# Waiting for the bank of a score tile ahead of the value products

**Profile.** One profiled execution on the slowest core, in us unless ns is written; L12 is line 12 of the kernel. 1 busy time (PEld: TensorE's weight loads), 2 busy tenths in 40 slices (PEclk: granted clock), 3 DMA queues, 4 the chain that ended last, 5 costly groups with the idle time before them and its releaser, 6 DMA issues. The chain is left out here.

```text
span 1567.2 us, 22136 instructions
## 1 busy us (share of the span) xinstructions
PE 1532.4 (98%) x9018; PEld 1288.9 (82%) x9018; DVE 824.6 (53%) x1405; ACT 723.4 (46%) x1402; POOL 317.8 (20%) x270
## 2 busy tenths in 40 slices
PE   7999998999999999999999999999999999999999
PEld 6888887998898887888888888668887888888887
DVE  5346556556435755745234443668956544244442
ACT  4346545455654544544124443567844443134431
POOL 0000142001430001344013431032001433024420
PEclk9999999999999999999999999999999999999999
DMA  6212112323220103233223332110022333223331
GB/s 234 75 41 88 54 55 89 129 68 108 78 89 27 39 1 108 82 107 119 90 79 102 100 111 75 48 44 14 16 66 81 105 97 122 80 81 98 114 111 41
DMA packets 37462, 128.07 MB, mean 82 GB/s; under 512 B 4192, under 2 KB 8944, under 8 KB 37360
## 3 DMA queue, kind: packets, MB, share of 16 engines
q1 hardware_dynamic: 37360, 126.65, 24.9%
HBM read 124.54 MB, written 2.10 MB: 81 GB/s over the span
## 5 line engine op out<-in xcount | busy, mean ns | idle before, releaser
L321 PE MATMUL bank<-hhi,whi 128*128 128x512 f32 (+2 forms) x1064 | 418.3, 393 | 2.8 <-ACT hhi L1936 1.8
L323 PE MATMUL bank<-hhi,wlo 128*128 128x512 f32 (+2 forms) x1064 | 414.4, 390 | 0.0
L322 PE MATMUL bank<-hlo,whi 128*128 128x512 f32 (+2 forms) x1064 | 414.2, 389 | 0.0
L312 DVE TENSOR_TENSOR wlo<-wstage,whi 128x1024 fp32r<-128x1024 f32 (+9 forms) x250 | 278.6, 1117 | 112.2 <-ACT whi L302 111.8
L302 ACT CAST whi<-wstage 128x1024 fp32r<-128x1024 f32 (+9 forms) x250 | 236.1, 949 | 135.6 <-PE bank L323 131.7
L2421 DVE SCALAR_TENSOR_TENSOR cr<-bank,vc,cr 128x511 f32<-128x511 f32 (+1 forms) x168 | 125.9, 749 | 217.1 <-ACT cr L2360 214.1
L321 PEld LDWEIGHTS bank<-hhi,whi 128*128 128x128 f32 (+2 forms) x1064 | 198.7, 187 | 49.3 <-ACT hhi L1936 4.3
L323 PEld LDWEIGHTS bank<-hhi,wlo 128*128 128x128 f32 (+2 forms) x1064 | 198.6, 187 | 43.2
L322 PEld LDWEIGHTS bank<-hlo,whi 128*128 128x128 f32 (+2 forms) x1064 | 198.7, 187 | 41.7 <-issue 0.5
L2360 ACT ACTIVATE cr<-bank,vc 128x512 f32<-128x512 f32 x84 | 65.5, 780 | 248.5 <-PE bank L323 246.1
L2466 POOL TENSOR_TENSOR cr<-cr,cr 128x512 f32<-128x512 f32 x44 | 94.4, 2146 | 315.4 <-DVE cr L2421 280.7
(11 more groups left out here) (412 smaller groups left out, 2298.5 us busy)
## 6 DMA issues: line engine op xcount, KB each, us to landing
wstage<-in_wts SPq DMA_DIRECT2D x147, 512.0 KB, 3.5
wstage<-in_wts SPq DMA_DIRECT2D x32, 704.0 KB, 4.0
wstage<-in_wts SPq DMA_DIRECT2D x14, 768.0 KB, 4.3
xT<-in_x SPq DMA_DIRECT2D x4, 512.0 KB, 5.3
xt<-in_x SPq DMA_DIRECT2D x4, 512.0 KB, 5.9
out<-ob SPq DMA_DIRECT2D x8, 256.0 KB, 2.3
U<-in_rel_ext SPq DMA_DIRECT2D x6, 256.0 KB, 9.0
wstage<-in_wts SPq DMA_DIRECT2D x2, 603.0 KB, 3.9
```

The source lines that it names most:

```text
L312: e.tensor_tensor(K.wlo[i % 3][:, p], K.stage[i % 3][:, p], K.whi[i % 3][:, p].bitcast(F32), SUB).then_inc(*K.dve.up(("wlo", i) if last el ...
L321: e.matmul(o, lh, rh, start=start, stop=False)
L322: e.matmul(o, lh, rl, start=False, stop=False)
L323: return e.matmul(o, ll, rh, start=False, stop=stop)
```

**Starting point.**

- median of three runs: 1569.39 us
- span of the profiled execution: 1567.2 us
- TensorE busy (matmuls): 1532.4 us, 98%
- VectorE busy: 824.6 us, 53%
- ScalarE busy: 723.4 us, 46%
- GpSimd busy: 317.8 us, 20%
- DMA, mean over the span: 82 GB/s

**Reference program.**

```python
def causal_block_attention(q, k, v, log_decay=None):
    ...
        logits = jnp.einsum('bhqd,bhkd->bhqk', qc, k).astype(jnp.float32)
        if log_decay is not None:
            logits = logits + args[2][..., None] - log_decay[:, :, None, :]
        logits = jnp.where(key_idx[None, :] <= q_idx[:, None], logits, -jnp.inf)
        p = jax.nn.softmax(logits, axis=-1).astype(v.dtype)
        return jnp.einsum('bhqk,bhkd->bhqd', p, v)
...
def memory_cross(qm, k_mem, v_mem, q_gain, k_gain):
    ...
    logits = jnp.einsum('bshd,bmhd->bhsm', q, k).astype(jnp.float32)
    p = jax.nn.softmax(logits, axis=-1).astype(v_mem.dtype)
    return jnp.einsum('bhsm,bmhd->bshd', p, v_mem).reshape(b, s, MEM_WIDTH)
```

**Patch.** The wait for a score's bank, and for its operands, is taken out of the score into a function `claim`, which may be called earlier. In the second and third attention it is called between the transposes and the value products: for a causal head of the third attention in the same step, whose score comes last, and else one step ahead of the score. Items with i = 0 and the first attention (which has `A.st`) keep their waits at the score.

```diff
--- before.py
+++ after.py
@@ -1042,12 +1042,23 @@
 def pe_att(e, q, K, A):
     N = len(A.items)
 
+    claimed = {}
+
+    def claim(ts):
+
+        for t in ts:
+            if t not in claimed:
+                H = A.heads[A.items[t][0]]
+                b = (A.S4 if A.items[t][0] < 4 else A.S).take(q, (A.name, "S", t))
+                for r in H.ready:
+                    q.wait_ge(*K.at(r))
+                claimed[t] = (t, A.items[t][1], H, A.n(t), b)
+
     def score(ts):
-        at = [(t, A.items[t][1], A.heads[A.items[t][0]], A.n(t), (A.S4 if A.items[t][0] < 4 else A.S).take(q, (A.name, "S", t))) for t in ts]
+        claim(ts)
+        at = [claimed[t] for t in ts]
         z = {}
         for t, i, H, n, b in at:
-            for r in H.ready:
-                q.wait_ge(*K.at(r))
             z[t] = e.matmul(b[:, 0:n], H.q(i), H.k(n), start=True, stop=not (H.causal or H.low or H.add or H.tri))
         for t, i, H, n, b in at:
             if H.low:
@@ -1092,12 +1103,18 @@
             z = e.matmul(o, A.pt[A.name, "pt", t][:, j * P:(j + 1) * P], A.heads[h].v(j), start=j == 0, stop=j == n // P - 1)
         z.then_inc(*K.pe.up((A.name, "pv", t), frees=[(A.name, "pt", t)]))
 
+    def behind(t):
+        return 0 <= t < N and A.R is not None and A.items[t][0] >= 4
+
     for t in A.steps:
-        late = 0 <= t < N and A.R is not None and A.items[t][0] >= 4
+        late = behind(t)
         if 0 <= t < N and A.scored(t) and not late:
             score(A.scored(t))
         if 3 <= t <= N + 2:
             turn(t - 3)
+        n = t if late else t + 1
+        if A.st is None and 0 < n < N and A.scored(n) and A.items[n][1] > 0 and (late or not behind(n)):
+            claim(A.scored(n))
         if 5 <= t <= N + 4:
             pv(t - 5)
         p = A.post(t)
```

**Predicted.** The prediction took TensorE, busy 98% of the span, to bound the kernel. Its terms, -3 + 4 + 3.5, summed to about +4.5 us, a time of 1574 us, range 1565 to 1582 us.

**Outcome.** The kernel now needs 0.66% more time.

The changed kernel takes 1580.62 us (median of 5 runs, 1578.49 to 1584.08), the kernel before 1568.91 us beside it (5 runs, 1567.73 to 1569.88). The ratio is 1.0066, 95% interval [1.0047, 1.0085]: about 10 us slower by the ratio (11.7 us between the two medians), clear of the noise.

What follows compares the result with a forecast made beforehand.

Steps and rivals of the forecast that it cites:

- surcharge of 0.1 us on the first product of a score: Second and third attention: without the bank's wait, weights could load under the value products; half counted, a gain of 3 us.
- the other explanation: First product of a score: the switch from 128 to 64 rows may be the real cause of its extra time.
- no cost in the second attention: Second attention: its scores have four banks, so no added stalls were expected there.
- +4 us in the causal heads of the third attention: Value products and transposes no longer cover the wait: 0.65 us once per each of 12 heads, half absorbed later.
- the very tile the estimate came from: Third attention: exponential from 1100.42 for 0.78 us, value products from 1100.64 inside it; they would start near 1101.3.
- +3.5 us for the memory heads of the third attention: The claim now stands ahead of a projection too; six claims cost about 0.6 us each.
- The projection that the estimate was read from: Third attention's memory heads: product at 1028.06 ran inside the exponential of 1028.38; the score waited 0.43 us more.
- the two that the forecast gave the whole attention: Third attention: a score tile was said to have only two banks, hence the added stalls.

**Why the prediction was right in its direction and too small in its size.**

The main cause of the 10 us: the wait for the bank now stands in front of work that used to run during that very wait. The value products (and projections, for the memory heads of the third attention) come behind it in TensorE's queue and are held up until ScalarE has finished an exponential that only the later score needs: in one place they waited 1.38 us and began 0.15 us after it had ended. Moving all the early waits from just ahead of the value products to just behind them took the kernel from +9.4 us to +3.6 us at an equal clock, and all waits of value products for exponentials vanished; the 3.6 us that stay are, by the trace, the projections that still stand behind such a wait (3.2 us in that stretch), which no run tested by itself. "At an equal clock" means: the mean distance of a kernel's spans from the line that the spans of 31 runs of the kernel before follow against TensorE's mean granted clock.

- **Predicted: the changed kernel is slower, 1574 us within 1565 to 1582.** Measured 1580.62 us: the right way and inside the range, but 11.7 us more by the two medians (9.4 us at an equal clock) where 4.6 us were forecast (1574 less 1569.39).
- **Predicted: -3 us, half of a surcharge of 0.1 us on the first product of a score, which its wait might cause.** This step failed. The first product of a 256-wide score took 382 ns with its wait in front and 382 ns without; its neighbour 278 ns both times. The gain is nil, and so it is for the 96-row products of the third attention's causal heads (369 ns before, 364 ns after at 256 columns). The forecast named the other explanation itself, the switch from 128 to 64 rows, and counted half for it. What causes the surcharge was argued, not tested: in these pairs TensorE goes from products over 128 rows to products over 64 rows. The Trainium skill, page "TensorEngine Tiling (Array Packing)", section "Key Properties", says that changing the tiling mode drains TensorE; the trace agrees so far as the surcharge sits at that change and stays when the wait goes.
- **Predicted: no cost in the second attention, as its scores have four banks.** This step failed as well. With four banks a pair of items (an item is one head and one block of 128 queries) needs exponentials of three and four items back, which are done by the time of its score; the wait now comes ahead of the value products of the step before, where the newer one is at times not done. With the early waits in this attention alone its causal scores took 82.1 us in place of 79.5, and the kernel +1.9 us at equal clock. Only 1.0 us of that shows as idle time in front of value products; another 1.0 us is in their durations, whose sum rose from 31.9 to 32.9 us. A product that had to wait starts together with its weight load (both at 542.81 us, 0.43 us for the product), where before the load had started 0.11 us ahead (537.25, 537.36 us, 0.33 us).
- **Predicted: +4 us in the causal heads of the third attention, one stall of 0.65 us in each of 12 heads, half of it absorbed.** Too large: +2.3 us with the early waits there alone (88.7 us in place of 86.1 from first to last score). There were five stalls of 0.16 to 0.42 us, 1.3 us in all; 0.7 us of waits in front of the scores went, and the durations of the value products rose by 1.9 us. At the very tile the estimate came from, the value products began 0.38 us after the transposes in place of 0.33: the exponential, which had begun 0.55 us behind the score ahead of it, now began 0.10 us before that score. TensorE had stalled at four tiles before this one, and ScalarE was ahead by then.
- **Predicted: +3.5 us for the memory heads of the third attention, six claims of 0.6 us.** The mechanism was right, the size too small: +5.0 us with the early waits there alone. The mis-sized part is the length of a stall: there were five, of 0.6 to 1.4 us, 4.4 us in sum. The projection that the estimate was read from had begun 0.32 us ahead of the exponential (1028.06, 1028.38 us), so the wait now leaves that time open too, and its product waited 0.74 us; and at the longest stall ScalarE began its exponential late, having waited 1.47 us for VectorE's row maximum. These heads rotate over three banks, not over the two that the forecast gave the whole attention.

In sum the terms were 0 + 1.9 + 2.3 + 5.0 = 9.2 us in place of -3 + 0 + 4 + 3.5 = 4.5 us; 3 of the 4.7 us between them are the gain that did not exist. That the two terms of the third attention together came close (7.3 us for 7.5) is luck: one was 1.7 us too large, the other 1.5 us too small.

Whether a wait that is already satisfied costs anything can be read from the second attention of the changed kernel (timeline; the exponential's last instruction, then transposes and value products):

```profile
536.53 0.19 ACT L1157 ACTIVATION_READ_ACCUMULATOR tmp<-bank,fox_mx 128x1 f32 x1
...
536.96 0.39 PE L1088 MATMUL bank<-ident,tmp 128*128 128x128 f32 x2
...
537.19 1.00 PE L1103 MATMUL bank<-fv,fox_pt 128*128 128x64 f32 x8
...
542.54 0.38 PE L1088 MATMUL bank<-ident,tmp 128*128 128x128 f32 x2
542.56 0.19 ACT L1157 ACTIVATION_READ_ACCUMULATOR tmp<-bank,fox_mx 128x1 f32 x1
...
542.81 0.43 PE L1103 MATMUL bank<-fv,fox_pt 128*128 128x64 f32 x2
```

And the first of these places in the kernel before, where no wait for a bank stood between the two:

```profile
531.54 0.39 PE L1077 MATMUL bank<-ident,tmp 128*128 128x128 f32 x2
...
531.77 1.00 PE L1092 MATMUL bank<-fv,fox_pt 128*128 128x64 f32 x8
```

At 537.19 the exponential had ended at 536.72 (536.53 + 0.19), and the value products follow the transposes by 0.23 us, exactly as before the change (531.54 to 531.77). At 542.81 it had ended at 542.75, and they follow by 0.27 us, with a first product of 0.43 us; before the change it was 0.22 us and 0.33 us at that place (537.14, 537.36). So a wait that had been satisfied for 0.47 us cost nothing there, as the wait in front of a score had cost its first product nothing; one that was satisfied only 0.06 us ahead cost something that no idle time shows.

**What to carry to other kernels.**

In this kernel a wait belonged as late as its own work allowed: every instruction of TensorE between the earlier and the later place was cover that was given away. Before moving a wait ahead, ask whether it costs anything by itself where it stands; a second reading shows that cheaply: look for a place where the same kind of wait is long satisfied, and see whether the gap there differs from one without a wait. When idle time in front of one group disappears from a profile, look for it in front of the groups ahead of it; here, in the third attention, 1.1 us left the scores and 5.7 us came up in front of value products, a projection and some transposes.

**What the runs showed of the hardware.**

In five of the six profiled executions TensorE's clock fell to half somewhere between 1050 and 1080 us, for 3 to 10 us, at places that varied. Granted clock, after (the columns: window, length, busy of each engine, granted TensorE clock, DMA share, GB/s):

```profile
1060.00:1065.00 5.00, 2.80 (x15) 2.07 (x13) 3.59 (x10) 2.57 (x8) 1.22 (x2) 0.74 0.00 0
1065.00:1070.00 5.00, 4.77 (x24) 4.07 (x21) 3.42 (x8) 3.68 (x13) 0.00 (x0) 0.50 0.00 0
1070.00:1075.00 5.00, 5.00 (x35) 4.77 (x36) 3.73 (x10) 4.13 (x13) 2.11 (x3) 0.74 0.00 0
```

It fell from 2.4 to 1.2 GHz at about 1062 us, where TensorE had just waited 2.2 us for VectorE's result of the last memory heads, and came back some 10 us later; the loss is 5 x (0.26 + 0.50 + 0.26) = 5.1 us. Before the change the fall at the same place in the work was shorter (granted 0.72 in 1050 to 1055 us and 0.93 in 1055 to 1060 us, 1.75 us of full speed lost). With only the waits of the causal heads moved there was none from 1040 to 1085 us, though TensorE waited 2.0 us at the same place. With all early waits put behind the value products it fell early in the causal heads: granted 0.91, 0.50 and 0.57 in the three windows from 1055 to 1070 us.

There the causal scores spanned 91.2 us in place of 86.1, and the clock's loss is 5 x (0.09 + 0.50 + 0.43) = 5.1 us: the whole difference, so no cost of the early waits is left to be seen in the causal heads of that run. The Trainium skill, page "TensorE: Matmul & The Clock Gate", section "Terms", puts the penalty of throttled time at that time x (1 - K/N), where K/N is the granted share of the clock, so a half at half rate; this run agrees, with 5.1 us lost by that sum and 5.1 us measured. The longer falls came in all three profiled executions with early waits in the memory heads of the third attention and in none of the three without, but the mean clock over all runs doesn't differ (0.9952 before, 0.9956 after), so that they belong to the change isn't shown.
